# Softmax sums of four heads in one PSUM bank, and the product with their reciprocals in four pieces of 32 partitions

**Profiler page.** The page is one execution under the profiler, slowest core; times in us unless marked ns, Lnnn a source line. Parts: engine busy times, 40 slices in busy tenths (PEclk is TensorE's granted clock), DMA queues, the critical chain, the costliest instruction groups (busy, mean ns, idle before and its releaser), DMA issues.

```text
span 509.4 us, 8057 instructions; the slowest of 8 cores (504.3 to 509.4 us)
## 1 busy us (share of the span) xinstructions
PE 470.2 (92%) x2289; PEld 208.5 (41%) x2289; DVE 329.8 (65%) x487; ACT 274.3 (54%) x526; POOL 34.2 (7%) x85
## 2 busy tenths in 40 slices
PE   1779969998759999999999999999999999999993
PEld 1336434533324434443444434443444434443441
DVE  3202895825587817885579638883688648752975
ACT  5335557774635467447564577436654653447252
POOL 5800100100000100010000000010000000000000
PEclk9988999999979999999999999999999999999998
DMA  7999998407515921187116911384118221411124
GB/s 199 155 161 170 268 226 229 147 0 121 211 43 124 251 121 43 68 209 260 44 41 133 314 51 75 97 224 186 42 41 193 98 84 41 137 72 42 42 82 166
DMA packets 45117, 66.37 MB, mean 130 GB/s; under 512 B 27809, under 2 KB 30994, under 8 KB 45074
## 3 DMA queue, kind: packets, MB, share of 16 engines
q1 hardware_dynamic: 39680, 56.93, 36.9%
q0 software_dynamic: 5360, 8.91, 11.7%
q10 hardware_dynamic: 34, 0.01, 0.0%
HBM read 51.68 MB, written 16.78 MB: 134 GB/s over the span
## 4 chain that ended last, share of the span: by engine, by line
PE 82%; DVE 6%; DMA 5%; issue 3%; POOL 2%; ACT 2%; DVEq 0%; ACTq 0%; POOLq 0%
PE ps_all L335 53%; PE ps_all L434 22%; DMA w_in_sb<-w_in 4%; PE ps_all L399 2%; POOL w_in_sb L966 2%; PE ps_all L411 2%; PE ps_all L417 1%; DVE tpost L876 1%; DMA xin<-x 1%; DVE sB L817 1%; ACT xT L521 1%; PE ps_all L344 0%; DVE sA L817 0%; DVE sA L822 0%; DVE sA L813 0%
## 5 line engine op out<-in xcount | busy, mean ns | idle before, releaser
L335 PE MATMUL ps_all<-xT,w_in_sb 128*128 128x512 bf16 x1352 | 305.8, 381 | 5.2 <-DMA w_in_sb<-w_in 2.9
L335 PEld LDWEIGHTS ps_all<-xT,w_in_sb 128*128 128x128 bf16 x1352 | 129.5, 99 | 168.8 <-issue 24.7
L434 PE MATMUL ps_all<-w_out_sb,YT 128*128 128x512 bf16 x512 | 117.2, 384 | 10.1 <-DVE tpost L876 10.1
L876 DVE SCALAR_TENSOR_TENSOR tpost<-ps_all,rstd_y,postw_bc 128x1024 f32<-128x1024 f32 x32 | 41.0, 1282 | 81.7 <-ACT rstd_y L497 81.7
L434 PEld LDWEIGHTS ps_all<-w_out_sb,YT 128*128 128x128 bf16 x512 | 49.8, 99 | 72.8 <-issue 15.9
L489 ACT ACTIVATE junk<-ps_all 128x1024 bf16<-128x1024 f32 x32 | 32.7, 1023 | 76.2 <-PE ps_all L434 76.2
L817 DVE SCALAR_TENSOR_TENSOR sB<-sA,wcol 128x525 f32<-128x525 f32 (+1 forms) x48 | 36.5, 760 | 5.0
L883 DVE TENSOR_TENSOR xr<-tpost,xr 128x1024 f32<-128x1024 f32 x28 | 34.3, 1225 | 5.2 <-DVE tpost L876 5.2
L489 ACT ACTIVATE junk<-xin 128x1024 bf16<-128x1024 f32 x32 | 33.7, 1053 | 4.2 <-DMA xin<-x 3.0
L484 ACT ACTIVATE E<-ps_all 128x512 bf16<-128x512 f32 x64 | 34.7, 608 | 0.4 <-issue 0.2
L484 ACT ACTIVATE sgc<-ps_all 128x512 f32<-128x512 f32 x24 | 14.3, 597 | 29.3 <-PE ps_all L335 29.3
(11 more groups left out here) (85 smaller groups left out, 345.0 us busy)
## 6 DMA issues: line engine op xcount, KB each, us to landing
xin<-x SPq DMA_DIRECT2D x32, 512.0 KB, 9.2
xr<-x SPq DMA_DIRECT2D x28, 512.0 KB, 11.6
out<-xr SPq DMA_DIRECT2D x28, 512.0 KB, 2.6
w_in_sb<-w_in POOLq DMA_DIRECT2D x8, 288.0 KB, 27.4
out<-xin SPq DMA_DIRECT2D x4, 512.0 KB, 2.6
w_in_sb<-w_in POOLq DMA_DIRECT2D x8, 224.0 KB, 11.5
w_in_sb<-w_in POOLq DMA_DIRECT2D x8, 192.0 KB, 20.0
w_out_sb<-w_out POOLq DMA_DIRECT2D x5, 256.0 KB, 61.9
```

The source lines that it names most:

```text
L335: ins = e.matmul(ps[:, b, :], lhsT=weights(name, kb), rhs=xT[c % 2][:, kb, :], start=(kb == 0), stop=(kb == KB - 1))
L434: ins = e.matmul(ps[:, b + half, :], lhsT=YT[c % 2][:, kb, i * 128:(i + 1) * 128], rhs=w_out_sb[:, kb, half * 512:(half + 1) * 512], start ...
L876: e.scalar_tensor_tensor(out=tpost[:].rearrange("p (a f) -> p a f", a=2), in0=ps[:, b:b + 2, :], scalar=rstd_y[:, i:i + 1], in1=postw_bc[: ...
```

**Timings so far.**

- time, median of 3 runs: 510.48 us (508.57 to 511.19)
- profiled execution: its time, span of the slowest core: 510.91 us, 509.4 us
- busy: TensorE, VectorE, ScalarE: 470.2 us (92%), 329.8 us (65%), 274.3 us (54%)
- chain that ended last: TensorE 82%, VectorE 6%, DMA 5%, issue 3%, ScalarE 2%
- of it by line: L335 (input projection) 53%, L434 (output projection) 22%, L411 (`o`) 2%, L417 (`d`) 1%

**Task.**

```
qh = q.reshape(b, s, 4, 64)            # kh, vh likewise, 256 memory tokens
scores = einsum('bshd,bmhd->bhsm', qh, kh) * 64 ** -0.5
probs = softmax(scores, axis=-1)
y_a = einsum('bhsm,bmhd->bshd', probs, vh).reshape(b, s, 256)
...
y = concat([y_conv * silu(gc), y_pool * silu(gp), y_a * silu(ga)]) @ w_out
out = x + rmsnorm(y, post_w)
```

**Modification.** The four heads' sums go into one bank, once per chunk, after the second `o`: head h has 32 columns of ones and fills partitions 32h to 32h+31. ScalarE makes one reciprocal of that bank in R[0] instead of two. A head's 64 partitions of `o` now need the same 32 partitions of R[0] twice, so that VectorE's product is made in four instructions of 32 partitions and 512 columns each, into R[1]. The product with the gate stays one instruction for each pair, and the second pair's pieces wait until the first pair's gate product has read R[1].

```diff
--- before.py
+++ after.py
@@ -117,8 +117,9 @@
             for i in range(2):
                 take(("s", s[1], (s[2] * 2 + i) * 2 + s[3]))
         elif s[0] == "attn":
-            take(("o", s[1], s[2]))
-            take(("d", s[1], s[2]))
+            take(("o", s[1], s[2]), 4)
+            if s[2] == 1:
+                take(("d", s[1]))
         elif s[0] == "y":
             if s in (("y", nch - 2, 3), ("y", nch - 1, 0), ("y", nch - 1, 1), ("y", nch - 1, 3)):
                 ring_pair(s)
@@ -411,12 +412,13 @@
                         ins = e.matmul(ps[i * 64:(i + 1) * 64, bo, :], lhsT=v_sb[:, mb, h * 64:(h + 1) * 64],
                                        rhs=E[:, h * 2 + mb, :], start=(mb == 0), stop=(mb == 1))
                 ins.then_inc(s_fill[bo])
-                bd = take(("d", c, p))
-                for i in range(2):
-                    for mb in range(2):
-                        ins = e.matmul(ps[i * 64:(i + 1) * 64, bd, :], lhsT=ones_b[:, 0:64],
-                                       rhs=E[:, (p * 2 + i) * 2 + mb, :], start=(mb == 0), stop=(mb == 1))
-                ins.then_inc(s_fill[bd])
+                if p == 1:
+                    bd = take(("d", c))
+                    for h in range(4):
+                        for mb in range(2):
+                            ins = e.matmul(ps[h * 32:(h + 1) * 32, bd, :], lhsT=ones_b[:, 0:32], rhs=E[:, h * 2 + mb, :],
+                                           start=(mb == 0), stop=(mb == 1))
+                    ins.then_inc(s_fill[bd])
 
             def out_proj(c, i):
                 b = take(("y", c, i))
@@ -559,17 +561,17 @@
 
             def exps(c, p, mb):
                 if p == 0 and mb == 0:
-                    filled(("v", 1) if c == 0 else ("d", c - 1, 1))
+                    filled(("v", 1) if c == 0 else ("d", c - 1))
                 for i in range(2):
                     ei = (p * 2 + i) * 2 + mb
                     evacuate(("s", c, ei), E[:, ei, :], AF.Exp, scale=0.125)
 
-            def recip(c, p):
+            def recip(c):
                 if c > 0:
-                    e.wait_ge(s_yta, 2 * (c - 1) + p + 1)
-                evacuate(("d", c, p), R[p][:], AF.Ln)
-                read_out(("d", c, p))
-                e.activation(out=R[p][:], in_=R[p][:], func=AF.Exp, scale=-1.0).then_inc(s_rec)
+                    e.wait_ge(s_yta, 2 * c)
+                evacuate(("d", c), R[0][:], AF.Ln)
+                read_out(("d", c))
+                e.activation(out=R[0][:], in_=R[0][:], func=AF.Exp, scale=-1.0).then_inc(s_rec)
 
             def exp_table():
                 e.activation(out=dummy[:, 0:1], in_=eps_col[:], func=AF.Exp)
@@ -653,9 +655,8 @@
             conv_in(1, 2)
             exps(0, 1, 1)
             query(1, 0)
-            recip(0, 0)
             query(1, 1)
-            recip(0, 1)
+            recip(0)
             input_sumsq(2, 3)
             input_rstd(2)
             exps(1, 0, 0)
@@ -664,9 +665,8 @@
             post_norm(0, 0)
             exps(1, 1, 1)
             post_norm(0, 1)
-            recip(1, 0)
             tap(1, 0)
-            recip(1, 1)
+            recip(1)
             tap(1, 1)
             tap(1, 2)
             for i in range(2):
@@ -694,8 +694,7 @@
                 conv_in(c, 2)
                 exps(c, 1, 1)
                 post_norm(c - 1, 1)
-                recip(c, 0)
-                recip(c, 1)
+                recip(c)
                 if c + 2 < NCH:
                     input_sumsq(c + 2, 0)
                 for j in range(3):
@@ -859,11 +858,18 @@
             def attn_out(c, p):
                 yt_free(c)
                 b = filled(("o", c, p))
-                e.wait_ge(s_rec, 2 * c + p + 1)
-                e.tensor_tensor(out=R[p][:], in0=ps[:, b, :], in1=R[p][:], op=ALU.mult).then_inc(s_read[b])
+                e.wait_ge(s_rec, c + 1)
+                if c > 0 or p > 0:
+                    e.wait_ge(s_yta, 2 * c + p)
+                for i in range(2):
+                    h = 2 * p + i
+                    for k in range(2):
+                        r = slice(64 * i + 32 * k, 64 * i + 32 * k + 32)
+                        ins = e.tensor_tensor(out=R[1][r, :], in0=ps[r, b, :], in1=R[0][32 * h:32 * h + 32, :], op=ALU.mult)
+                        ins.then_inc(s_read[b])
                 read_out(("o", c, p))
                 read_out(("in", "ga%d" % p, c))
-                e.tensor_tensor(out=YT[c % 2][:, 6 + p, :], in0=R[p][:], in1=sga[c % 2][p][:], op=ALU.mult).then_inc(s_yta)
+                e.tensor_tensor(out=YT[c % 2][:, 6 + p, :], in0=R[1][:], in1=sga[c % 2][p][:], op=ALU.mult).then_inc(s_yta)
 
             def post(c, i):
                 t = 4 * c + i
```

**Outcome.** Run time went up by 6.6%.

The changed kernel takes 543.6 us (542.49 to 545.27, 4 runs) against 510.11 us: 1.0661 times the time before, 95% interval 1.0633 to 1.0688, or 33.5 us more. The forecast was 528 us with a range of 518 to 537. In some executions of these kernels the cores of one die show a lower granted clock and take longer; the ratios leave those out.

A forecast was written before the change was run, and what follows sets the result against it. The prediction took TensorE as the bound, busy 92% of the span. Chunks 2 to 6 (10 us), chunk 1 (5), chunk 0 (2) and the last chunk (1) sum to 18 us over about 510: 528 us, range 518 to 537.

The forecast's parts named there:

- A piece costs what a whole product costs: VectorE's product: a piece of 32 partitions takes as long as a whole product of 512 columns, 0.68 us.
- VectorE's added work per chunk: Three more pieces for each of two products add 4.1 us per chunk on VectorE.
- The first product's later start: The first product starts only at the second sum's reciprocal, 0.6 us later.
- The wait in each of chunks 2 to 6: Output projection: tile 2's read comes later, so TensorE stands 2 us before tile 3; five chunks make 10 us.
- The clock: No term of the prediction, which summed only time per chunk from later VectorE work and TensorE's waits.
- Chunk 0: Both products' results come by about 120.5, while output tile 0 wants the last about 1.8 us after 116.77: 2 us.
- Chunk 1 and the last chunk: Chunk 1: TensorE already waits for VectorE, so added work and later reciprocal cost 5 us; last chunk: 1 us.
- TensorE's matmuls of the sums: The eight matmuls of the sums on TensorE stay eight; no change counted.
- ScalarE's saving: One Ln and one Exp fewer in each chunk, about 1.2 us, frees little because TensorE bounds the kernel.

**Why the prediction was right in its direction and wrong in its size.**

The main cause of the 33.5 us is the product in pieces of 32 partitions. With the pieces alone, and two banks of sums as before, the kernel took 533.1 us against 510.5; with the one bank of sums alone, and whole products that leave out each head's own reciprocal, 509.6; with two banks of sums and four pieces by columns, 510.8. The pieces put about 4.7 us of work for each chunk into VectorE ahead of the reads that free PSUM banks, TensorE waits for these banks, and after about half of the longer waits it runs at a lower clock for some microseconds. Two steps of the forecast failed: it counted waits alone and left the clock out, near 8 us, and it took the waits themselves as 18 us, where they came to some 25.

- **A piece costs what a whole product costs: right.** The forecast took 0.68 us for 32 partitions of 512 columns; it is 0.687 us, 64 of them 44.0 us where 16 whole ones were 10.9.
- **VectorE's added work per chunk, taken as 4.1 us: a little small.** From the first product's start to the end of what stands between it and the last two convolution products, a chunk took 3.53 us before (249.68 to 253.21) and takes 8.20 us after (263.65 to 271.85), 4.67 more. Four pieces take 2.84 us, so they start 0.72 us apart, (2.84 - 0.69) / 3, each after the end of the one before; four pieces of 128 columns of 0.28 us took 0.88 together, so they start 0.20 us apart and overlap. The Trainium skill, page "VectorE: DVE Perf Modes", section "Two Vector instructions with no wait between them", gives as a model that an instruction whose operands start in another quadrant of 32 partitions than the last one's starts only when all earlier ones have ended; the two spacings agree with it.
- **The first product's later start, taken as 0.6 us: 0.39.** It waits for the one reciprocal, which comes after the second pair's attention, and starts 5.18 us after the chunk's attention begins on TensorE, where it was 4.79.
- **The wait in each of chunks 2 to 6, taken as 2 us in time: mis-sized, 2.9 us.** There tile 3 of the output projection needs the PSUM banks that VectorE's read of tile 2 frees. The forecast moved that read by 3.6 us (4.1 and 0.6 of the two points above, less 1.5 us that VectorE stood idle before the read, and 0.4 for the norm on ScalarE that the read needs). It moved by 4.28 us: from the start of a chunk's attention on TensorE to the end of that read it was 14.36 us, it is 18.64. Only 0.8 of the 1.5 us of idle time was used up, because the norm, behind the convolution taps in ScalarE's program order, now ends late and VectorE still stands 0.70 us for it. And the slack, taken as 1.6 us from the read's end to tile 3, was 1.35, since 0.26 us pass between the two even where tile 3 waits for the read (277.11 to 277.37). 4.28 - 1.35 = 2.93 us in each chunk; with the clock held up, chunks 2 to 6 took 14.8 us more than before (293.64 to 278.85), where the forecast had 10.
- **The clock: left out of the sum, and the largest error.** The forecast counted waits alone. On the slowest core tile 3 took 5.30, 6.44 and 5.30 us instead of 3.6 in three of the chunks 2 to 6 after waits of 3.14 us, and the granted clock in the first two of these was 0.68 and 0.55. Filling these waits with twelve matmuls whose results nobody uses made the changed kernel 6.2 us faster (543.6 to 537.4), and the clock then stayed at 1.00. The kernel before already showed it: a tile after a wait of 5.37 us took 5.85 us where others took 3.62. The Trainium skill, page "TensorE: Matmul & The Clock Gate", section "Part 1: The HAM clock gate", says that a throttle takes TensorE to half its rate when it has been idle and releases it by activity; the runs agree that idle time is what brings it, but not every wait does: in the changed kernel 21 of the 40 waits before tile 3 (chunks 2 to 6, eight cores) were followed by a slower tile.
- **Chunk 0, taken as 2 us: the wrong wait.** The forecast looked at the first output tile, which needs the products. But a block of the input projection before it gets the bank of the first product, and that waits 4.22 us for the four pieces, behind the single reciprocal; the block then runs at a granted clock of 0.55 and takes 3.29 us instead of 1.90. The stretch cost 5.6 us on the slowest core. The one bank of sums without pieces cost 3.0 us there, 1.6 of them in that block at a lower clock, so about half comes with the late reciprocal.
- **Chunk 1 and the last chunk: about right.** 5 us were forecast in chunk 1 and 4.3 measured, and 1 us in the last chunk and 1.8 measured.
- **TensorE's matmuls of the sums, taken as unchanged: a small gain.** Eight matmuls of 32 columns take 0.56 us (261.41 to 261.97), four of 64 columns took 0.53. The two attention steps of a chunk fell from 1.98 to 1.66 us. In the changed kernel it only makes TensorE stand earlier; with whole products chunks 2 to 6 took 1.9 us less than before.
- **ScalarE's saving, taken as worth little: right.** 9.9 us less busy time, and with whole products the time was the same within half a per cent.

So against the 18 us forecast, the waits came out at some 25, and the rest, near 8 us, is the clock: 6.2 us after the waits of chunks 2 to 6, which filling them gave back, and about 2 us after the wait of chunk 0 on the slowest core (1.4 us in that block and 0.6 in the scores behind it), read from the trace alone. The two halves of the change do not add up singly: the pieces alone cost 22.6 us and the one bank alone gains 0.8. In chunks 2 to 6 they make 12.3 and -1.9 us, together 20.8, and 14.8 with the waits filled. The 4.4 us between 10.4 and 14.8 are in the main, by the rows, the 0.39 us by which the products start later and the 0.38 us that TensorE gains and then waits out, five times; no run tests this sum. Why the clock falls after one wait of 3.14 us and not after the next one is not settled by these runs.

**What to carry to other kernels.**

In this product (float32, one input in PSUM) an instruction on VectorE should span all 128 partitions: cut into quarters by partitions it took 2.84 us instead of 0.68, cut by columns 0.88. A layout that saves an activation by packing several heads into one bank must be costed by what the reader of that bank then has to do. And where TensorE is nearly always busy, a new wait can cost more than its own length: look what the matmuls behind existing waits take, and add that. For a chain that has slack, find how much, since a third of the added work cost 2.3 us and the whole of it 33.5.

**What the runs showed of the hardware that was not expected.**

- Work put into a wait can pay: 60 matmuls more, 2.75 us in each of five chunks, and 6.2 us less in all, since the tile behind went from 5.30 or 6.44 us on the slowest core to 3.61.
- A wait of 2.06 us was followed by full speed in 36 of 40 places of the kernel with the pieces alone (blocks of 1.89 us in chunks 2 to 6 of eight cores; 2.31 to 2.38 in the other four), but in chunk 0 of the kernel with one bank of sums and whole products a block took 2.50 to 3.47 us after a wait of 2.06 us on four of the eight cores (granted clock 0.53 on the slowest), and full speed followed on the other four. What TensorE did before the wait differs between the two kernels' places, but not between the cores.
- Matmuls that fill 32 columns each in four different groups of columns ran eight in 0.56 us, where eight whole ones of the input projection take 1.7 us (22.45 us for 104).
